# Row ring, tile-wise chunk ends, moved embedding projection and 12 weight slots in a two-layer encoder trunk

### What is the reference?

```python
def trunk(x, p, weights):
    ...
    for i in range(DEPTH):                                   # 2
        h = rmsnorm(x, norm_mix[i])
        x = x + mixer_block(h, w_in[i], ...)
        x = x + expert_choice_ffn(rmsnorm(x, norm_ffn[i]), w_router[i], w_gate_e[i], w_up_e[i], w_down_e[i])
        x = x + jax.nn.sigmoid(rmsnorm(x, norm_ple[i]) @ w_ple_gate[i]) * (p[i] @ w_ple_proj[i])
    return rmsnorm(x, norm_final)

def mixer_block(h, w_in, ...):
    u = h @ w_in                       # 1024 x (2592 + 4 * 1024 gate columns)
    oa = global_attention(qa, ka, va)  # q and k normed and rotated
    ob = conv_module(ub, ...)
    oc = window_attention(qc, kc, vc, sink)
    od = gla_mixer(qd, kd, vd, rd, zlr, ...)   # gated linear attention, two directions
    merged = 0.0
    for i, o in enumerate((oa, ob, oc, od)):
        merged = merged + sigmoid(gates[:, :, i]) * (o @ w_branch[i])
    return merged @ w_out

def expert_choice_ffn(h, w_router, wg, wu, wd):              # 16 experts, 2 * N / 16 rows each
    aff = softmax(h @ w_router)
    gate, idx = top_k(aff.T, cap)
    xe = h[idx]
    ye = ((silu(xe @ wg) * (xe @ wu)) @ wd) * gate
    return zeros.at[idx].add(ye)
```

### What was edited?

- `RING`: the experts' weights use 12 slots (8 of `raw`, 4 in the space of `hT`) in place of 24.
- Norms write to a ring of two row buffers `xnb` (`h2b`, six tiles, ahead of the router), and `rows` keeps x. `rows` is loaded again from `x_res` ahead of the residual adds and after the experts, not after each norm; SyncE, not GpSimd, loads it.
- At the start x is loaded on SyncE ahead of the weights, tile by tile, with the identity apart from the other constants; the gain is loaded first on GpSimd.
- The first chunk after a norm runs tile by tile, and so does the last chunk of the gate product; two tiles of the next layer's norm lie inside the latter.
- The squares of q and k, the roots and the convolution's sigmoid move under the chunks of the input projection.
- `p` is loaded and transposed under the output projection; its product is made in twelve pieces of 512 columns: four ahead of the norm, two in it, six after the router's transposes. The results are kept in `pp`.
- Nine of twelve branch transposes move into the first loop of the linear attention; the linear attention's own follow in three groups, with a gate step between. Branch weights and the first gates are loaded earlier.

```diff
+ES, RING = 24, 12
...
-        raw += [at(f"raw{RAW + i}", [128, 1024], H0 + i * 4096) for i in range(12)]
-        raw += [at(f"raw{RAW + 12 + i}", [128, 1024], M0 + 4 * 8192 + i * 4096) for i in range(3)]
+        raw += [at(f"raw{RAW + i}", [128, 1024], H0 + i * 4096) for i in range(RING - RAW)]
+        pp = at("pp", [128, NT, D], U0 + (NT * D + D) * 4)
+        xnb = at("xnb", [128, 2, D], U0 + (2 * NT * D + D) * 4)
+        h2b = at("h2b", [128, NT, D], H0 + KT * TOK * 4)
...
+            load_x(0)
+            sp.dma_start(cst[:, 0:128], consts[:, 0:128]).then_inc(s_id, 16)
+            load_x(1)
             for l in range(DEPTH):
-                with sp.Fori(0, NCH // 2) as i:
-                    for j in range(8):
-                        load(l * SPL + i * 8 + j, j, w_in_f, l * D + (j % 4) * 256, 2,
-                             i * (2 * CW) + (j // 4) * CW, CW)
+                for ck in range(NCH):
+                    for j in range(4):
+                        load(l * SPL + ck * 4 + j, ck % 2 * 4 + j, w_in_f, l * D + j * 256, 2, ck * CW, CW)
+                        if l == 0 and ck == 0:
+                            load_x(j + 2)
...
                 with sp.Fori(0, NE - 1) as e:
                     for s in range(ES):
-                        sp.wait_ge(s_lo, l * SPL + e * ES + (S_E + s + 1 + RAW))
+                        sp.wait_ge(s_lo, l * SPL + e * ES + (S_E + ES + s - RING + 1 + RAW))
                         expert(e + 1, s)
+                sp.wait_ge(s_sca, l * 256 + 256)
+                for t in range(NT):
+                    sp.dma_start(rows[:, t, :], x_d[t * 128:(t + 1) * 128, :]).then_inc(s_xin[t], 16)
...
+            def norm_out(l, n, t):
+                normalise(l * 3 + n, l * 18 + n * 6, t, xnb[:, t % 2, :])
...
+                    if ck == 1:
+                        dve.wait_ge(s_ea, l * AAPL + 6 + 6)
+                        for t in range(NT):
+                            x = u[:, t, QA:QA + 384]
+                            sq = rA[:, t % 2, 0:3].rearrange("p h a d -> p (h a d)")
+                            V.tensor_tensor(sq, x, x, ALU.mult)
+                            dve.drain()
+                            V.tensor_reduce(rqk[:, t, :], heads(sq), AX.X, ALU.add)
...
+                for t in range(3):
+                    pe.wait_ge(*normed(l, T_N0, t))
+                    chunk(l * SPL, CW, u_free, [t], False)
+                    norm_t(l, 0, T_N0, t + 2, xnb[:, t % 2, :])
+                norm_t(l, 0, T_N0, 5, xnb[:, 1, :])
+                chunk(l * SPL, CW, u_free, [3, 4, 5])
...
+                        branch_transposes(branch_units(n)[0])
...
-                wait_alone(pe, s_fev, l * NF + NF + 1)
-                for c in range(2):
-                    if c == 1:
-                        wait_alone(pe, s_od, l + 1)
-                    for t in range(NT):
-                        transposes(None, t % 2, [ublk[:, t, 2 * c + k // 2, 0, (k % 2) * 128:(k % 2) * 128 + 128]
-                                                 for k in range(4)], (s_tlo, l * TLL + (T_G + 6 * c + t + 1)))
+                pe.wait_ge(s_od, 2 * l + 1)
+                branch_transposes(9)
+                branch_transposes(10)
+                gate_step(l, F_TAIL, 2, KT)
+                pe.wait_ge(s_od, 2 * l + 2)
+                branch_transposes(11)
...
+                for n in range(4):
+                    p_product(n)
...
+                for t in range(NT):
+                    norm_t(l, 1, T_N1, t, h2b[:, t, :], True)
+                    if t < 2:
+                        p_product(4 + t)
+                    else:
+                        router(t - 2)
...
+                for n in range(6, 12):
+                    p_product(n)
                 wait_alone(pe, s_pick, l + 1)
...
-                norm(l, 2, T_N2)
-                for c in range(2):
-                    s = l * SPL + (S_P + 8 * c)
-                    chunk(s, 512, lambda t: (s_ed, l * ADPL + (AD_P + 6 * (c - 1) + t + 1 + 6)))
-                    branch_chunk(s + 4, lambda t: (s_ea, l * AAPL + (AA_P + c * 6 + t + 1 + 6)))
+                for t in range(3):
+                    pe.wait_ge(*normed(l, T_N2, t))
+                    chunk(l * SPL + S_P, 512, g_free(0), [t], False)
+                    norm_t(l, 2, T_N2, t + 2, xnb[:, t % 2, :])
+                norm_t(l, 2, T_N2, 5, xnb[:, 1, :])
+                chunk(l * SPL + S_P, 512, g_free(0), [3, 4, 5])
+                chunk(l * SPL + (S_P + 4), 512, g_free(1), [0, 1, 2], False)
+                chunk(l * SPL + (S_P + 4), 512, g_free(1), [3], False)
+                chunk(l * SPL + (S_P + 4), 512, g_free(1), [4], False)
+                if l < DEPTH - 1:
+                    for t in range(2):
+                        norm_t(l + 1, 0, T_N0, t, xnb[:, t, :])
+                chunk(l * SPL + (S_P + 4), 512, g_free(1), [5])
```

More of the change, by code:

```diff
@@ L249, in build @@
         idx_s = moe("idx_s", [CAP, 1], U32)
-        raw += [moe(f"raw{ES - 1}", [128, 1024])]
+        e_at[:] = [U0 + (2 * NT * D + 3 * D) * 4, M0]
+        top = moe("top", [48, CAPP])
+        topi = moe("topi", [48, CAPP], U32)
         m_at = [M0]
@@ L319, in build @@
         zlT = mix("zlT", [33, 128])
-        osq = mix("osq", [128, 256])
         PS = ctx.enter_context(nc.psum_tensor("PS", [128, 8, 512], F32))
         s_cst = sem("s_cst")
-        s_raw = [sem(f"s_raw{i}") for i in range(ES)]
+        s_id = sem("s_id")
+        s_raw = [sem(f"s_raw{i}") for i in range(RING)]
         s_hi = sem("s_hi")
@@ L422, in build, with branch_units, branch_bank, branch_src @@
         TLL = TPL - 12
+        def branch_units(n):
+            return [k for k, (kind, m) in enumerate(T_UNITS)
+                    if (kind == "AB" and m == n) or (kind == "C" and 2 * m + 1 == n)]
+        def branch_bank(k):
+            kind, m = T_UNITS[k]
+            return PS[:, (4, 3, 5)[m] if kind == "D" else 3, :].rearrange("p (k n) -> p k n", n=256)
+        def branch_src(k, h):
+            kind, m = T_UNITS[k]
+            if kind == "AB":
+                return [ublk[:, m, b, 0, h * 128:(h + 1) * 128] for b in (0, 1)]
+            return [ublk[:, t, 2 if kind == "C" else 3, 0, h * 128:(h + 1) * 128] for t in (2 * m, 2 * m + 1)]
+        def branch_dst(k, part):
+            kind, m = T_UNITS[k]
+            if kind == "AB":
+                return urblk[:, m, 0:2, part, :]
+            return urblk[:, 2 * m:2 * m + 2, 2 if kind == "C" else 3, part, :]
+        def pp_bank(n):
+            return (0, 1, 4, 5)[n % 4] if n < 6 else (0, 1, 4)[n % 3]
+        def p_done(eng, l, n):
+            c, t = n // 6, n % 6
+            if t < NT - 1:
+                eng.wait_ge(s_ppm, (2 * l + c) * (NT - 1) + t + 1)
+            else:
+                eng.wait_ge(s_used, l * SPL + S_PP + 2 * c + 2 + SPLIT)
         def gate_bank(f):
@@ L576, in _ @@
             pool.drain().then_inc(s_eps, 1)
[L577 to L580, removed]
+            nc.gpsimd.memset(w2b[:], 0.0)
+            pool.drain()
             for l in range(DEPTH):
-                load_gain(norm_mix[bass.ds(l, 1), :])
                 for k in range(2):
@@ L604, in _ @@
                 wait(s_small, l * NSM + NSM)
+                wait(s_cst, 16)
                 nc.gpsimd.tensor_scalar(gqk[:, 4:6, :], gqk[:, 4:6, :], 8.0, None, ALU.mult)
@@ L686, in _ @@
                     wait(s_sca, l * 256 + e * 16 + 16)
[L689 to L699, removed]
+                wait(s_xn, l * 18 + 18)
+                if l < DEPTH - 1:
+                    load_gain(norm_mix[l + 1:l + 2, :])
+                    store_x(l * ADPL + AD_P + 6 + 6)
+                else:
+                    load_gain(norm_final.rearrange("(a d) -> a d", a=1))
         @block.scalar
@@ L746, in t_hi, with p_hi @@
                 A(dst, src, ACT.Copy).then_inc(s_thi, 1)
+            def p_hi(l, t):
+                t_hi(l * TPL + (T_P + t), oT[0][:, :, t * 128:(t + 1) * 128], tbank(t, 2))
             def tbank(j, n=4, w=128):
                 return PS[:, 6 + j % 2, 0:n * w].rearrange("p (k n) -> p k n", n=w)
[L751 to L757, removed]
-                    for c in range(2):
-                        t_hi(l * TPL + (j0 + 2 * t + c), dst[:, 4 * c:4 * c + 4, t * 128:(t + 1) * 128], tbank(c))
@@ new lines, in norm_square, with w_hi, u_out @@
+            def norm_square(l, j0, t):
+                if t >= 2:
+                    act.wait_ge(s_tp, l * TPL + (j0 + 2 * t - 2))
+                mean_square(t)
+            def w_hi(l, n):
+                hi_part(l * SPL + n, n, 2 * CW, l * LAND[n] + (R_W * 16 + 16))
+            def u_out(l, ck, t):
+                if ck == 0 and l > 0:
+                    if t < 3:
+                        act.wait_ge(s_xst[(0, 2, 5)[t]], l * 32)
+                    else:
+                        act.wait_ge(s_ed, l * ADPL + 6)
+                if ck == 0 and t < 3:
+                    act.wait_ge(s_xn, l * 18 + (1, 3, 6)[t])
```

(265 more changed lines are left out.)

474 lines of the change are left out of this document (239 added, 235 removed).

### Where does the old version spend its time?

The page is one execution under the profiler, slowest core; times in us unless marked ns, Lnnn a source line. Parts: engine busy times, 40 slices in busy tenths (PEclk is TensorE's granted clock), DMA queues, the critical chain, the costliest instruction groups (busy, mean ns, idle before and its releaser), DMA issues.

```text
span 3265.8 us, 45051 instructions
## 1 busy us (share of the span) xinstructions
PE 2936.4 (90%) x15468; PEld 2376.2 (73%) x15468; DVE 1973.6 (60%) x2548; ACT 1679.0 (51%) x2320; POOL 352.3 (11%) x362
## 2 busy tenths in 40 slices
PE   5989989989869999996979899899896999999966
PEld 4988877868746666664779888788685666666655
DVE  2135872447378888885231559533564788888833
ACT  3223335234258888885232333452332788888832
POOL 2012000006001011011010200000240011011010
PEclk9999989979879999997979999899896999999978
DMA  5112112137289999995131121121565899999832
GB/s 190 49 32 85 57 56 69 55 100 244 110 302 373 375 371 373 375 373 172 55 102 33 54 75 57 57 80 38 144 215 194 309 372 373 375 371 373 310 132 86
DMA packets 378229, 617.78 MB, mean 189 GB/s; under 512 B 20448, under 2 KB 141376, under 8 KB 377984
## 3 DMA queue, kind: packets, MB, share of 16 engines
q1 hardware_dynamic: 356080, 539.69, 47.7%
q0 software_dynamic: 20304, 70.21, 7.3%
q10 hardware_dynamic: 1728, 6.29, 0.5%
HBM read 553.20 MB, written 62.91 MB: 189 GB/s over the span
## 4 chain that ended last, share of the span: by engine, by line
PE 72%; ACT 9%; DVE 8%; issue 5%; DVEq 3%; DMA 2%; ACTq 1%; POOL 0%; POOLq 0%
PE PS L1462 18%; PE PS L1433 14%; PE PS L1435 14%; PE PS L1434 13%; ACT whi L714 5%; PE PS L1415 3%; DVE wlo L997 1%; PE PS L1553 1%; DVE zacc L1121 1%; PE PS L1704 1%; ACT L947 1%; ACT L714 1%; PE PS L1648 1%; DVE rows L1019 1%; PE PS L1618 1%
## 5 line engine op out<-in xcount | busy, mean ns | idle before, releaser
L997 DVE TENSOR_TENSOR wlo<-raw,whi 128x1024 fp32r<-128x1024 f32 (+2 forms) x880 | 1024.2, 1206 | 602.8 <-ACT whi L714 596.7
L714 ACT ACTIVATE whi<-raw 128x1024 fp32r<-128x1024 f32 (+2 forms) x880 | 886.2, 1036 | 502.5 <-PE PS L1435 485.7
L1462 PE MATMUL PS<-hT,fhi 128*128 128x512 f32 (+1 forms) x2048 | 460.1, 347 | 13.6 <-ACT fout L732 8.0
L1433 PE MATMUL PS<-whi,xeT 128*96 128x512 f32 x1024 | 411.9, 402 | 12.8 <-DVE wlo L997 10.3
L1435 PE MATMUL PS<-whi,xeT 128*96 128x512 f32 x1024 | 405.4, 396 | 0.0
L1434 PE MATMUL PS<-wlo,xeT 128*96 128x512 f32 x1024 | 403.5, 394 | 0.0
L1433 PE MATMUL PS<-whi,hT 128*128 128x432 f32 (+1 forms) x960 | 362.7, 378 | 17.3 <-DVE rows L1399 9.1
L1462 PEld LDWEIGHTS PS<-hT,fhi 128*128 128x128 f32 x2048 | 324.2, 193 | 73.3 <-issue 27.3
L1434 PE MATMUL PS<-wlo,hT 128*128 128x432 f32 (+1 forms) x960 | 360.1, 375 | 0.0
L1435 PE MATMUL PS<-whi,hT 128*128 128x432 f32 (+1 forms) x960 | 359.9, 375 | 0.0
L1462 PE MATMUL PS<-hT,flo 128*128 128x512 f32 (+1 forms) x1024 | 268.5, 344 | 0.0
(11 more groups left out here) (273 smaller groups left out, 3967.2 us busy)
## 6 DMA issues: line engine op xcount, KB each, us to landing
raw<-in_w_gate_e SPq DMA_DIRECT2D x256, 512.0 KB, 10.5
raw<-in_w_up_e SPq DMA_DIRECT2D x256, 512.0 KB, 10.8
raw<-in_w_down_e SPq DMA_DIRECT2D x256, 512.0 KB, 11.2
raw<-in_w_in SPq DMA_DIRECT2D x64, 512.0 KB, 4.3
raw<-in_w_in SPq DMA_DIRECT2D x48, 432.0 KB, 3.3
rows<-x_res POOLq DMA_DIRECT2D x36, 512.0 KB, 8.3
x_res<-rows POOLq DMA_DIRECT2D x30, 512.0 KB, 4.3
gate_logits<-raw SPq DMA_DIRECT2D x32, 384.0 KB, 2.7
```

The source lines that it names most:

```text
L714: A(whi[slot % SPLIT][:, 0:w], raw[slot][:, 0:w], ACT.Copy).then_inc(s_hi, 1)
L997: V.tensor_tensor(wlo[j % SPLIT][:, 0:w], raw[j % slots][:, 0:w], whi[j % SPLIT][:, 0:w].bitcast(F32), ALU.subtract).then_inc(s_lo, 1)
L1433: nc.tensor.matmul(out, x[0], w[0], start=first, stop=False)
L1462: m = nc.tensor.matmul(PS[:, bb, 0:(t1 - t0) * 128], w[wn], x[xn](t0, t1), start=first and p == 0, stop=last and p == 2)
```

### How long did it take before?

| what | value |
|---|---|
| profiled execution | 3267.64 us, span 3265.8 us |
| TensorE busy | 2936.4 us (90%), 15468 matmuls |
| VectorE, ScalarE, GpSimd busy | 1973.6, 1679.0, 352.3 us |
| mean granted TensorE clock | 0.932 |
| DMA | 617.78 MB, mean 189 GB/s |
| chain that ended last | TensorE 72%, ScalarE 9%, VectorE 8%, issue 5% |
| raw<-in_w_gate_e, 256 loads of 512 KB | 10.5 us from issue to landing (median) |
| matmuls on the transposed embedding (`oT`) | 288 of 256 columns, two layers |

### What was predicted before the run?

TensorE, busy for 90% of the span, was taken to bound the kernel. Gains summing to 168 us, less 10 us for the twelve slots, gave about 3106 us, range 3060 to 3160 us.

### Faster or slower?

The kernel now needs 4.7% less time.

The changed kernel takes 3109.95 us, the median of 4 runs (3104.95 to 3117.0), against 3264.31 us before it (4 runs, 3262.92 to 3266.78). The ratio is 0.9528, with a 95% interval of 0.9512 to 0.9543: 154 us less.

The account below looks back on a forecast made before the run.

Parts of the forecast that it names:

- The start, 30 us: Kernel start: rows come ahead of weights and gain, projection starts tile by tile while later tiles are normalised; 30 us off.
- The stage behind the experts: After the experts: p transposes and five of six tile norms leave the path; 18 us per layer, 36 in all.
- the embedding term: Embedding projection: half as many, twice as wide matmuls, six of twelve products fill the top-k wait; 18 us in all.
- The routers: Ahead of both routers, at layer border and in tail: ring and tile-wise ends give 45 us, slow-clock transposes included.
- The rotation, 15 us: Rotation of q and k: moving their squares under the projection gives 15 of the 20.5 us.
- The branch transposes, 24 us: Branch stage: the branch transposes give 12 us per layer, 24 in all, with their slow clock.
- Twelve slots, 10 us against: Expert stage: 12 weight slots for 24 shorten the lead of the loads; 10 us allowed as cost.
- The rival, that twelve slots starve the experts: Experts: slots no longer cover gathers and scatters, each of 32 experts waits some 6 us, 3290 us; slower given 0.04.

Follow-up runs that it names:

- the run with the first gather alone: Changed kernel with the first expert's thirteenth and later weight loads held until the first gather of rows has landed; 3096.4 us (ratio 0.9489).

### Why the prediction held, and which of its steps did not

The prediction was 3106 us (3060 to 3160); 3109.95 was measured. The main cause of the 154 us is time that TensorE had spent idle or at a low granted clock around the norms, mostly between the experts' end and the next projection. That stretch, in both layers together, fell from 325.8 to 201.8 us: TensorE's idle time in it from 108 to 49 us, its busy time from 218 to 153, and the clock behind the first gate product rose from 0.85 and 0.86 to 0.95. With the tiles' transposes that moved into layer 1's projection (+5.9 us) counted in, 118 of the 160 us between the profiled spans lie there. Putting back only the order of before (all six tiles normed, then the products) gave 3179.0 us: the tile-wise order is worth 69 us. The remaining 85 us are what that run kept against the kernel before: 63 us in the same stretch, out of which the embedding's transposes and projection had moved, 12 us from rows loaded ahead of weights at the start, and the rotation's 17 (90 us between the two profiled spans); what the shorter way to the first branch product gave besides, the branch stage, the routers and the first gather took back. Of the 63 us, 44 are busy time of TensorE and 19 idle time. No run undid the moves behind the 63, the 12 and the 17 us one by one, so these three are read from the stages; leaving out two thirds of the embedding's matmuls in the kernel before gained 15.3 us of the 63.

- **The start, 30 us.** The first projection product came 33.2 us earlier (52.3 to 19.1 us), and the projection grew by 5.8 us with the transposes inside it: 27.4 us net. The term held.
- **The stage behind the experts.** The prediction counted 36 us for the heads of the two gate stages (experts' end to first gate product), 18 for the embedding projection and 45 for layer border, routers and tail: 99 us. The heads alone gave 45 (41.3 and 41.7 us to 18.9 each), and the stretch 118 without the routers. The mechanism was right and the size too small. In the embedding term the step that failed is that only half of its products would leave the path, those under the top-k's wait: with two thirds of all twelve left out the changed kernel gained 2 us, as TensorE then waited 4.1 us longer for the norm ahead of the router and its router matmuls took 4.0 us longer. The same cut in the old place gained 15.3 us. So the move freed nearly the whole of what the projection had cost, some 23 us (an estimate, one and a half times 15.3).
- **The routers.** The prediction took idle time ahead of both routers off, within the 45 us. The idle of 5.6 us ahead of the router's norm did go, to 1.2 and 1.5 us. Yet router norm and top-k took 55.4 and 53.4 us, 52.3 and 51.9 before. The gap was filled with embedding products, the stage did not end sooner, and this part of the term failed.
- **The rotation, 15 us.** The prediction moved the squares of q and k under the projection. The stage is 34 us shorter, of which half is work that only moved: in each layer one gate step, the product of one block of 128 gate columns, of about 8.5 us now stands in the mixers. That leaves 17 us. The waits fell from 20.5 to 7.3 us. The term held.
- **The branch transposes, 24 us.** The prediction moved most of them into the linear attention's loop, for 12 us per layer. This step missed. The way to the first branch product did shrink by 7.7 and 9.6 us with a gate step of 8.5 us more in it. But TensorE then waited 9.9 and 9.6 us for the first gates, which leaves some 15 of the 24 us. ScalarE had the split of a branch weight slot (its copy to `whi`) ahead of their sigmoid, and that slot's load stood in SyncE's order behind the last store of gate logits. With that split moved behind two groups of gates the stage had no gap left and was 12.7 and 11.7 us shorter, and the kernel took 3080.69 us. The prediction counted only the work that moved, not which transfer the engines' order would now wait for.
- **Twelve slots, 10 us against.** The prediction charged them for a shorter lead of the weight loads over TensorE in the expert stage. The size was nearly right, the reason was not. The experts themselves took 567.2 and 567.7 us (568.3 and 567.1 before): 12 slots cover the loads. What was lost, 8.8 us, lies ahead of them, 4.3 and 4.5 us between the top-k and the first expert product. With a short ring the splits of the first slots release new weight loads just ahead of the first gather, four of 512 KB 1.6 us ahead of it in layer 0. When those loads were held until the gather had landed, that stretch fell from 14.6 and 14.5 to 11.2 us. The Trainium skill, "DMA: Bandwidth & Descriptors", section "Issuing engines are not separate DMA queues", says that transfers run on the same 16 DMA engines and interleave, whichever engine starts them. By that, SyncE's loads and GpSimd's gather meet; this trace agrees, with the rows there 8.2 us behind the gather's issue among the loads and 4.9 us without them.

The rival, that twelve slots starve the experts and the time ends at 3290 us, did not come. That the total is within 4 us is in part luck: the stretch behind the experts gave 118 us where 99 had been counted with the routers in it, while the branch transposes brought some 15 of 24 us, and the branch, output and router stages, which took in the embedding work, grew by some 9 us beyond the wait for the gates.

### What carries over to other kernels?

Where a norm of several tiles stands between products, let each tile's product start when that tile is ready: here undoing that alone cost 69 us, and not only in idle time: the granted clock behind the first gate product was 0.83 and 0.87 with all tiles normed first, 0.95 tile by tile. Work moved into another engine's wait costs almost nothing there (2 us for a cut that was worth 15.3 in the old place), but follow the in-order engines around it: one split ahead of a sigmoid cost some 24 us of stage time. When a buffer ring gets shorter, ask what the first releases will collide with, not only whether the steady state is covered.

### What was not expected of the hardware?

The linear attention's loops up to the first branch product are the same instructions in the changed kernel, in the run with the split of branch slot 3 moved and in the run with the first gather alone, but their granted clock differs. The windows of layer 0 and layer 1, in the changed kernel and in the run with the gather alone:

```profile
449.06:673.70 224.64, 215.68 (x1473) 183.00 (x1474) 83.60 (x165) 81.06 (x119) 0.00 (x0) 0.92 0.22 64
1995.05:2215.38 220.33, 211.36 (x1474) 179.17 (x1474) 83.60 (x165) 80.98 (x119) 0.00 (x0) 0.95 0.22 65
```

```profile
453.69:672.17 218.48, 208.20 (x1474) 177.20 (x1474) 83.61 (x165) 81.07 (x119) 0.00 (x0) 0.96 0.22 66
1986.40:2202.25 215.85, 206.88 (x1474) 175.74 (x1474) 83.63 (x165) 81.00 (x119) 0.00 (x0) 0.97 0.23 66
```

Between the two runs 10.6 us separate the two layers' windows, with VectorE and ScalarE busy as long. This is why small effects were read from the stage that an edit touches, not from the medians alone. What decides the clock in this stage stays open; no run was made for it.

The weight loads' landing hardly moved with half the slots, 10.1 us for the experts' gate weights (10.5 before), and 100 us from the middle of the expert stage ran as before (TensorE busy 98.99 us, 374 GB/s there):

```profile
1200.00:1300.00 100.00, 98.98 (x453) 68.75 (x452) 87.18 (x84) 86.91 (x97) 10.84 (x12) 1.00 1.05 374
```
